# Half of a weight unit's low parts, cut on VectorE ahead of the first masked Gram copy or behind the fourth

## What was changed

The first half of the low parts of the unit that follows the pair's second is cut at another place in VectorE's program: not between the evacuation of the pair's second unit and the first masked copy, but after the fourth masked copy, the two copies of decay columns (`lasts`) and the spreading of the group norm's factors (`spread`), ahead of the fifth masked copy. The same instructions run on all engines. The place is run 15 times, at the turn of every pair but the last; the first pair's own start is as it was.

```diff
                 cut_pair(0, d2, 0)
                 cut_pair(0, d2, 1)
                 dense(1, d2)
-                cut_pair(1, d2, 0)
                 gram.keep(0)
                 gram.keep(1)
                 tail.variance()
@@
                 gram.keep(3)
                 gram.lasts()
                 tail.spread()
+                cut_pair(1, d2, 0)
                 for m in range(4, 8):
                     gram.keep(m)
                 tail.scale()
```

## What the kernel has to compute

```python
def step(S, inp):
    r_t, w_t, k_t, v_t, a_t, b_t = inp
    sa = jnp.einsum('bhij,bhj->bhi', S, a_t)
    S = S * w_t[:, :, None, :] + sa[..., None] * b_t[:, :, None, :] + v_t[..., None] * k_t[:, :, None, :]
    y = jnp.einsum('bhij,bhj->bhi', S, r_t)
    return S, y
...
y_f, k_f = rwkv7_direction(r, k, v, kk, wd_f, ad_f, w0_fwd, w_up_fwd, a0_fwd, a_up_fwd, k_a, False)
y_b, k_b = rwkv7_direction(r, k, v, kk, wd_b, ad_b, w0_bwd, w_up_bwd, a0_bwd, a_up_bwd, k_a, True)
y = y_f + y_b
```

## The kernel as it stood

| | before |
|---|---|
| median of 3 runs | 1942.8 us (1939.5 to 1942.93) |
| profiled execution | 1940.74 us, span 1938.9 us |
| PE busy | 1898.4 us (98%) |
| DVE busy | 1395.9 us (72%) |
| ACT busy | 949.1 us (49%) |
| POOL busy | 379.4 us (20%) |
| chain that ended last | PE 82%, DVE 10%, issue 6% |
| granted TensorE clock | 0.996 |

### Its profile

One profiled execution on the slowest core, in us unless ns is written; L12 is line 12 of the kernel. 1 busy time (PEld: TensorE's weight loads), 2 busy tenths in 40 slices (PEclk: granted clock), 3 DMA queues, 4 the chain that ended last, 5 costly groups with the idle time before them and its releaser, 6 DMA issues.

```text
span 1938.9 us, 33906 instructions
## 1 busy us (share of the span) xinstructions
PE 1898.4 (98%) x11491; PEld 1659.1 (86%) x11491; DVE 1395.9 (72%) x2502; ACT 949.1 (49%) x1716; POOL 379.4 (20%) x452
## 2 busy tenths in 40 slices
PE   7999999999999999999999999999999999999997
PEld 6888889888888888888888788888888888888886
DVE  5777557888888888888888855856565655656565
ACT  5666544555555555555555445544343444444343
POOL 2000001344444444444444531000000000000001
PEclk9999999999999999999999999999999999999999
DMA  8555766433333333333333237566666665666653
GB/s 239 144 151 150 186 181 170 132 93 86 83 90 93 93 93 93 87 85 84 89 93 95 93 110 239 153 195 188 191 187 194 195 190 186 187 195 194 191 185 122
DMA packets 415371, 281.25 MB, mean 145 GB/s; under 512 B 14075, under 2 KB 372701, under 8 KB 414557
## 3 DMA queue, kind: packets, MB, share of 16 engines
q1 hardware_dynamic: 414560, 277.43, 49.4%
q10 hardware_dynamic: 764, 3.21, 0.4%
HBM read 278.52 MB, written 2.10 MB: 145 GB/s over the span
## 4 chain that ended last, share of the span: by engine, by line
PE 82%; DVE 10%; issue 6%; ACT 0%; POOL 0%; DMA 0%; SPq 0%; DVEq 0%; POOLq 0%; ACTq 0%
PE bank L1730 19%; PE bank L1734 10%; PE bank L1901 9%; PE bank L1749 6%; PE bank L1748 6%; PE bank L1750 6%; PE bank L1903 4%; DVE wlo L919 3%; PE bank L2029 2%; PE bank L2047 2%; PE bank L2052 2%; PE bank L1880 1%; PE bank L1882 1%; PE bank L1881 1%; PE bank L1986 1%
## 5 line engine op out<-in xcount | busy, mean ns | idle before, releaser
L1730 PE MATMUL bank<-xT,whi 128*128 128x512 f32 x1664 | 418.8, 397 | 0.3 <-DVE xT L969 0.3
L1730 PEld LDWEIGHTS bank<-xT,whi 128*128 128x128 f32 x1664 | 303.6, 189 | 56.7 <-DVE xT L969 0.7
L1901 PE MATMUL bank<-xT,whi 128*128 128x512 f32 x1024 | 315.8, 416 | 0.1
L1526 DVE TENSOR_TENSOR wlo<-raw,whi 128x1024 fp32r<-128x1024 f32 x126 | 154.4, 1226 | 162.5 <-ACT whi L878 158.2
L1734 PEld LDWEIGHTS bank<-xT,wlo 128*128 128x128 f32 x1664 | 223.0, 191 | 14.6
L878 ACT ACTIVATE whi<-raw 128x1024 fp32r<-128x1024 f32 x126 | 133.2, 1058 | 205.6 <-PE bank L1750 205.6
L1734 PE MATMUL bank<-xT,wlo 128*128 128x256 f32 x1664 | 227.0, 282 | 0.0
L919 DVE TENSOR_TENSOR wlo<-raw,whi 128x1024 fp32r<-128x1024 f32 (+1 forms) x119 | 181.7, 1539 | 44.4 <-ACT whi L459 40.7
L451 ACT ACTIVATE whi<-raw 128x1024 fp32r<-128x1024 f32 x192 | 201.0, 1047 | 0.0
L1748 PE MATMUL bank<-whi,ft 128*128 128x512 f32 x512 | 199.3, 389 | 0.0
L1749 PE MATMUL bank<-wlo,ft 128*128 128x512 f32 x512 | 199.3, 389 | 0.0
(11 more groups left out here) (252 smaller groups left out, 3493.6 us busy)
## 6 DMA issues: line engine op xcount, KB each, us to landing
raw<-in_w_in SPq DMA_DIRECT2D x106, 1024.0 KB, 6.0
raw<-in_w_ffn_up SPq DMA_DIRECT2D x64, 1024.0 KB, 6.4
raw<-in_w_ffn_down SPq DMA_DIRECT2D x64, 1024.0 KB, 5.0
raw<-in_w_out SPq DMA_DIRECT2D x16, 1024.0 KB, 5.2
raw<-in_w_in SPq DMA_DIRECT2D x4, 768.0 KB, 4.6
xtok<-in_x SPq DMA_DIRECT2D x2, 1024.0 KB, 6.0
upg<-in_g_up SPq DMA_DIRECT2D x16, 128.0 KB, 3.5
hres<-in_x ACTq DMA_DIRECT2D x1, 2048.0 KB, 10.5
```

The costliest lines, as they stand in the source:

```text
L1526: V.tensor_tensor(wlo[:, u % 2, 0:1024], raw[:, (u + 2) % 4, 0:1024], whi[:, u % 2, 0:1024].bitcast(f32), ALU.subtract)
L1730: M(bank[:, :], hi[:, P * k:P * k + P], xT[:, k, :, :], start=k == 0, stop=False)
L1901: M(bank[:, :], hi[:, P * k:P * k + P], xT[:, k, :, :], start=k == 0, stop=False)
```

## On the chip

New time over old: 1.0088, so slower.

| | before | after |
|---|---|---|
| median | 1942.71 us (1939.5 to 1942.93) | 1959.2 us (1958.68 to 1959.42) |
| ratio | | 1.0088, 95% interval 1.0071 to 1.0106 |
| profiled span | 1938.9 us | 1957.6 us |
| DVE busy | 1395.9 us | 1411.7 us (72%) |
| POOL busy | 379.4 us | 390.6 us (20%) |

The kernel became 16.5 us slower, 1.10 us for each of the 15 turns. The same instructions run in both, and yet VectorE is busy 15.8 us longer and GpSimd 11.2 us longer: instructions of both have become longer.

The account below looks back on a forecast made before the run. VectorE was taken to bound the kernel at a pair's turn. Stretch of 0.5 to 0.9 us less 0.2 slack gave 0.3 to 0.8 a turn, 5 to 12 us over 15 turns, likeliest 8: 1950.5 us, range 1942 to 1957.

Parts of the forecast that it names:

- The step that copies five to eight come no earlier, so that the second `DT` gives TensorE's gain back: Behind the moved cut: nearly all of TensorE's gain, about 1 us a turn at most, is lost at the second `DT`.
- 0.2 us of slack: Between the second `DT` and TensorE's product of it: at most 0.2 us of gain a turn can stay.
- The stretch of the cut: Moved cut beside GpSimd's first `DT` and masked product: 0.5 to 0.9 us longer, delaying copies five to eight.
- the waits that the shortened stretch uncovered: Ahead of the moved cut: no such waits counted; copies one to four were to come about 1.1 us earlier.
- The strongest way to the other side: Cut not stretched, second `DT` not binding: about 0.45 us a turn stays, for 1936 us; no separate chance given.

## Afterwards

### Why the direction was right and the size too small

**The main cause.** VectorE copies eight Gram banks under masks in each turn; GpSimd makes its first `DT` from the first four copies and its second `DT` when the eighth is done, and TensorE's product of the second `DT` waits for that. The kernel is 16.5 us slower mainly because the moved cut, which now stands in front of the fifth copy, starts about 0.1 us behind GpSimd's first `DT` and ends only 1.08 us behind its end: 2.17 us instead of 1.21 in 13 of the 15 turns. With the first `DT` held back so that it no longer met the cut, and nothing else changed, the cut took 1.22 us and the loss was 5.5 us instead of 16.5. The rest of the cause is 0.35 us a turn of waits in front of the cut, told below.

**The step that copies five to eight come no earlier, so that the second `DT` gives TensorE's gain back: right, and the argument was too kind.** The waits of the Gram products' weight loads fell from 15.9 to 5.0 us, and more than that came back at the products of the two `DT`, where the matmuls waited 19.7 us instead of 0.6. Counted from the state update in front of the turn, the second `DT` started 1.30 us later and TensorE's product of it 1.11 us later, so about 0.2 us of slack was there, as forecast.

**The stretch of the cut: right in kind, mis-sized.** The estimate was 0.5 to 0.9 us, from a cut that had met half a microsecond of a GpSimd copy, and thought of two engines that slow each other. Measured: 0.96 us. They don't slow each other; the second to start waits for the first. The remainder of the `DT` when the cut started was 765.54 + 1.20 - 765.65 = 1.09 us, and the cut ended 1.08 us behind it. In the old place with two GpSimd products started 0.15 us behind the cut, the cut kept its 1.21 us and the kernel its time (ratio 1.0006); with one started 0.30 us ahead, the cut took 1.82 us and the kernel 13.65 us more. The line that the estimate came from already held the answer: 776.61 + 1.88 - 777.98 = 0.51 us of the copy were left, and that cut took 0.39 us more than 1.21. A remainder of 0.51, 0.74 and 1.09 us made the cut 0.39, 0.61 and 0.96 us longer, each time the remainder less 0.12 or 0.13.

The Trainium skill states this order of things: by its page "SBUF — State Buffer", section "Who interferes with whom", a VectorE instruction with two SBUF inputs contends with a GpSimd instruction that reads SBUF, and whichever issues first keeps the port while the other is blocked. The traces here agree in both directions: 2.17 us for the cut when it came second, and 1.95 us for the `DT` when that did.

**A term put at nothing, the one that failed most: the waits that the shortened stretch uncovered.** The prediction let copies one to four come 1.1 us earlier and copies five to eight at the old time plus the stretch. But VectorE then reached the first copy and the variance (the small step behind the second copy) before their operands: of 1.14 us, 0.79 remained in front of the moved cut, and 0.35 us went into waiting, most of it at these two. The run with the first `DT` held back shows this by itself: its cut took 1.22 us, and its eighth copy was still 0.33 us late. With the waits the sum is 0.96 + 0.35 - 0.2 = 1.1 us a turn, and 15 turns give 16.5 us; the prediction had 5 to 12 us, likeliest 8. The stretch alone, 0.96 - 0.2 = 0.76 us a turn, would have made 11.4 us, about 1954 us and inside the range. The prediction also has a slip in the sum: 0.9 less 0.2 is 0.7 us, not 0.8, so its own terms ended at 10.5 us and not at 12.

That this sum meets 16.5 us to the tenth is partly luck. Thirteen turns are 1.20 us longer each, because the product of the second `DT` also takes 0.50 us instead of 0.41, the last two turns go another way, and the profiled spans lie 18.7 us apart.

**The strongest way to the other side**, a cut that isn't stretched and a gain of 0.45 us a turn, did not come about. Its ceiling was well placed: with the cut left out altogether the kernel took 1933.45 us against 1941.05, 0.51 us a turn.

**What stays open.** Without the stretch there remains a loss of 5.5 us in the run with the first `DT` held back, and no run shows the moved cut with neither a neighbour nor a held `DT`. In the turn shown of that run the second `DT` ended at 763.87 + 1.17 = 765.04 us and TensorE's product of it started at 765.30, so there the first `DT`, for which TensorE waited 0.70 us, bound, and not the second. In the kernel after, where the second `DT` bound, the product started 0.05 us behind it. By an estimate from these times it could have come 0.2 us earlier here, which would leave about 0.15 of its 0.36 us of lateness to the waits alone. The loss is also a balance: holding the `DT` freed the second copy of `spread` in the last two turns, which takes 1.18 us there in the kernel before and 0.23 in this run.

### What to carry to other kernels

Before moving an instruction that reads two SBUF operands on VectorE, look at what GpSimd does in its new place, and above all which of the two will start first: here the later one stood for the rest of the earlier one, and what it cost hung on which of them the critical chain needed. Follow the neighbour one instruction on: putting the cut 0.4 us earlier freed it, and the two little copies behind it took the wait instead, for 24.0 us of loss in place of 16.5. Ask also what an earlier instruction will find: of the 1.14 us that the cut had held in the chain, 0.35 us turned into waits for operands. And an instruction that holds 1.14 us of the chain is worth what the next thing behind it lets through, here 0.5 us.

### What the runs showed of the hardware

- A blocked instruction is shown as busy: the cut of 2.17 us stands in the busy time of VectorE, with no idle time in front. A longer duration of an unchanged instruction is the mark to look for.
- Short copies with one SBUF input were blocked as well: the two copies of 128x128 that spread the group norm's factors went from 0.35 us to 1.70 us beside a `DT` and a `CT`. The kernel before shows it too, in its last two turns: the second of them took 1.18 us beside the `DT` instead of 0.22.
- The masked copies, which read their data from PSUM, were not blocked: they took 0.72 and 0.73 us beside GpSimd's first `DT` in the kernel before, and 0.72 us without company.
